# The convolution norm's sums of squares ahead of the last value tile, its root under that tile

### What does this kernel compute?

```python
z = a * jax.nn.sigmoid(g)
z = depthwise_conv(z, w_dw) + b_dw
mu = jnp.mean(z, axis=-1); var = jnp.mean(jnp.square(z - mu), axis=-1)
y = silu((z - mu) * lax.rsqrt(var + EPS) * ln_g + ln_b)
...
s = einsum(q, keys) * scale;  p = softmax(s)
w = p[:, :, 0] - lam * p[:, :, 1];  out = einsum(w, vals)
```

### Which lines change?

The sums of squares run on PE in one piece before the last value tile. ACT takes their root before it copies that tile, and then evaluates one element with Exp into a scratch column. The attention's part on PE begins with the scores of units 0 and 1, one behind the other. `root_of` leaves the attention's loop.

```diff
-            def gemm_M(bank, H, L, tts, halfway=None):
+            def gemm_M(bank, H, L, tts, ahead_of={}):
...
-                    if halfway and tt == tts // 2:
-                        halfway()
+                    if tt in ahead_of:
+                        ahead_of[tt]()
...
-                gemm_M(d_bank, hH, hL, 4, lambda: column_sums(
-                    lambda k: zc[:, k, 0:TX], CT, TX, psum[:, 6, :], "zc_ready"))
-
-                def z_square_sum(k):
-                    pe.wait_ge(zsq_ready, t.next("zsq_ready"))
-                    last = mm(psum[:, 7, 0:TX], ones, zsq[:, k, 0:TX], start=k == 0, stop=k == CT - 1)
-                    if k == CT - 1:
-                        last.then_inc(sums, t.one("sums"))
+
+                def z_sums():
+                    column_sums(lambda k: zc[:, k, 0:TX], CT, TX, psum[:, 6, :], "zc_ready")
+
+                def z_square_sums():
+                    column_sums(lambda k: zsq[:, k, 0:TX], CT, TX, psum[:, 7, :], "zsq_ready")
+
+                gemm_M(d_bank, hH, hL, 4, {2: z_sums, 3: z_square_sums})
...
                 moved_a()
-                z_square_sum(0)
                 moved_d()
                 scores(0)
-                for k in range(1, CT):
-                    z_square_sum(k)
                 scores(1)
                 keep_warm(8 if segs == 2 else 3, 5)
...
+                        if c == 3 and tt == 3:
+                            root_of(psum[:, 7, :], TX, CONV_W, eps6)
+                            f(osq_row[:, 0:1], eps6, ACT.Exp)
                         t.up("g")
                         act.wait_ge(gemm_done, t.at("g"))
                         f(val[:, tt, c * CC:c * CC + CC], psum[:, (bank + tt) % DB, 0:CC], ACT.Copy).then_inc(d_free, 1)
...
-                    if i == 0:
-                        root_of(psum[:, 7, :], TX, CONV_W, eps6)
```

### What did one profiled run look like?

How to read it: one execution, slowest core, us unless ns; L and a number is a source line. 1 busy time by engine, 2 the same in 40 slices (tenths; PEclk the granted TensorE clock), 3 DMA queues, 4 the chain that set the end, 5 groups by cost and what they waited for, 6 DMA issues and landing times.

```text
span 2103.5 us, 36156 instructions
## 1 busy us (share of the span) xinstructions
PE 2028.7 (96%) x13906; PEld 1791.6 (85%) x13906; DVE 1360.9 (65%) x2114; ACT 1019.0 (48%) x2014; POOL 162.6 (8%) x174
## 2 busy tenths in 40 slices
PE   6999998999999999999998999999999999999998
PEld 5899666888788888879966999999998999888997
DVE  5699687435556555577976667776666555786555
ACT  5475575314432232267556454445833544675443
POOL 0000000000010000100000002223030111000110
PEclk9999999999999999999999999999999999999999
DMA  7322364222222222223245545554312455444553
GB/s 285 121 83 99 120 241 181 93 88 100 80 100 88 92 100 100 100 89 143 91 164 226 180 154 180 181 191 181 111 41 81 160 185 194 180 161 142 190 187 120
DMA packets 40895, 294.54 MB, mean 140 GB/s; under 512 B 4544, under 2 KB 4544, under 8 KB 5456
## 3 DMA queue, kind: packets, MB, share of 16 engines
q1 hardware_dynamic: 40464, 290.73, 38.1%
q0 software_dynamic: 320, 2.26, 0.3%
HBM read 291.93 MB, written 1.05 MB: 139 GB/s over the span
## 4 chain that ended last, share of the span: by engine, by line
PE 87%; DVE 5%; ACT 4%; issue 1%; DMA 1%; SPq 0%; DVEq 0%; ACTq 0%
PE psum L650 21%; PE psum L648 21%; PE psum L649 21%; PE psum L1012 3%; PE psum L1016 3%; PE psum L1013 3%; PE psum L1219 2%; PE psum L886 2%; DVE weights_lo L1956 2%; PE psum L688 1%; PE psum L789 1%; PE psum L689 1%; PE psum L690 1%; PE psum L908 1%; ACT weights_hi L1358 1%
## 5 line engine op out<-in xcount | busy, mean ns | idle before, releaser
L1956 DVE TENSOR_TENSOR weights_lo<-raw_weights,weights_hi 128x2048 fp32r<-128x2048 f32 x225 | 512.6, 2290 | 175.4 <-ACT weights_hi L1358 175.0
L1358 ACT ACTIVATE weights_hi<-raw_weights 128x2048 fp32r<-128x2048 f32 x225 | 429.1, 1910 | 166.0 <-DMA raw_weights<-in_weights 144.8
L2035 DVE SCALAR_TENSOR_TENSOR xT<-psum,mods,xT 128x256 f32<-128x256 f32 x408 | 181.1, 479 | 201.2 <-PE psum L650 197.8
L650 PE MATMUL psum<-h_lo,weights_hi 128*128 128x512 f32 (+1 forms) x832 | 280.0, 337 | 0.0
L649 PE MATMUL psum<-h_hi,weights_lo 128*128 128x512 f32 (+1 forms) x832 | 279.1, 336 | 0.0
L648 PE MATMUL psum<-h_hi,weights_hi 128*128 128x512 f32 (+1 forms) x832 | 278.6, 335 | 0.1
L2830 POOL TENSOR_TENSOR ffsq<-ff 128x256 f32<-128x256 f32 (+1 forms) x128 | 116.3, 910 | 1607.8 <-ACT ff L1445 1124.5
L648 PE MATMUL psum<-weights_hi,h_hi 128*128 128x256 f32 x704 | 197.6, 281 | 0.0
L650 PE MATMUL psum<-weights_hi,h_lo 128*128 128x256 f32 x704 | 195.7, 278 | 0.0
L649 PE MATMUL psum<-weights_lo,h_hi 128*128 128x256 f32 x704 | 195.7, 278 | 0.0
L648 PE MATMUL psum<-g_hi,weights_hi 128*128 128x256 f32 x688 | 193.7, 282 | 0.0
(11 more groups left out here) (423 smaller groups left out, 4279.7 us busy)
## 6 DMA issues: line engine op xcount, KB each, us to landing
raw_weights<-in_weights SPq DMA_DIRECT2D x273, 1024.0 KB, 4.8
staged_x<-in_x_rows SPq DMA_DIRECT2D x1, 2048.0 KB, 9.4
masks<-in_masks POOLq DMA_DIRECT2D x1, 1152.0 KB, 6.8
ln_rows<-in_ln_rows POOLq DMA_DIRECT2D x1, 1024.0 KB, 7.1
out<-outrow SPq DMA_DIRECT2D x4, 256.0 KB, 2.1
rows<-in_rows SPq DMA_DIRECT2D x1, 584.0 KB, 9.8
consts<-in_consts SPq DMA_DIRECT2D x1, 388.0 KB, 3.4
cols<-in_cols SPq DMA_DIRECT2D x1, 306.0 KB, 2.8
```

The source lines that it names most:

```text
L650: last = mm(out, *pair(wh, vl), start=False, stop=i == len(terms) - 1)
L1358: f(w_hi[:, s, :], raw[:, s, :], ACT.Copy).then_inc(hi_done, 1)
L1956: tt_(w_lo[:, s, :], raw[:, s, :], w_hi[:, s, :].bitcast(F32), ALU.subtract).then_inc(lo_done, 1)
L2035: last = stt(xT[:, m, c], b[:, c], mods[:, l, which + m, v:v + 1], xT[:, m, c], ALU.mult, ALU.add)
```

### What were the times without the change?

| what | before |
|---|---|
| time, median of three | 2101.63 us |
| the profiled execution's own time | 2106.15 us |
| its span | 2103.5 us |
| PE busy | 2028.7 us (96%) |
| DVE busy | 1360.9 us (65%) |
| ACT busy | 1019.0 us (48%) |
| granted PE clock, 229.2 to 245.0 us (layer 0, attention opens) | 0.91 |
| granted PE clock, 1075.0 to 1085.0 us (layer 1, attention opens) | 1.00 |

### What was expected?

PE was taken to bound the kernel on average, with the chain leaving it where the change acts. Layer 0's 1.9 + 1.6 = 3.5 us and layer 1's 0.5 us gave 2101.6 - 4.0 = 2097.6 us, 2095.0 to 2100.3 in 8 of 10.

### Did it help?

The edit hardly moved the run time (-0.27%).

The changed kernel took 2097.55 us (median of 22 runs, 2092.63 to 2101.27) and the kernel before, in as many runs beside it, 2102.76 us (2100.08 to 2106.53). The ratio is 0.9973 with a 95% interval of 0.9967 to 0.9979: 0.27% faster, 5.7 us of 2102.76 (4.4 to 6.9).

The account below looks back on a forecast made before the run.

Parts of the forecast that it names:

- How much of the 3.25 us arrives: Layer 0's opening: root and table loads leave the loop, but behind a later start the third exponential pair gains 1.9 us.
- The clock at the opening: Layer 0, from unit 4's scores: with idle mostly gone PE's clock should stay up, worth about 1.6 us.
- Layer 1: Ahead of unit 4's scores: the modulation pair starts about 0.6 us later, PE's own order takes over; gain about 0.5 us.
- The gains should last to the end: Behind both layers' openings the chain runs on PE, so the gains last; sum 4.0 us.
- The root needing its table and delaying the last tile's copy: Last value tile: table loads delay copy and unit 0's scores, clock drops anyway, ending at 2103 us; slower given 0.03.
- the two chances near one half: Whole kernel: faster by over 0.2% (below 2097.4 us) 0.47, within 0.2% 0.50.

### Why was the prediction right about the opening and short of the gain?

The main cause of the measured 5.7 us (0.27%) is that the root and the two table loads around it, 1.28 + 0.69 + 1.28 = 3.25 us, no longer stand between ScalarE's exponentials at the opening of layer 0's attention. With the root put back into that place (and its one-element Exp gone), the sums and scores kept where the change has them, the kernel took 1.0009 of the time before (1.0000 to 1.0019): the whole gain was gone. Of the 6.03 us by which the traces of layer 0's attention differ, 1.85 us are the wait itself and the rest is PE's clock: 1.62 us at the opening, 2.56 us at and behind a later wait for the convolution branch's SiLU. With the root left where it was and both of PE's waits filled with matmuls that nothing reads, the same stretch was 4.24 us shorter.

The attention runs in units (a head and 128 queries each); the scores of the fifth, unit 4, are the first that waited behind the root. Modulation pairs are groups of 32 small matmuls that fill PE's order between units.

- **How much of the 3.25 us arrives.** Forecast 1.9 us, since the sums ahead of the last tile make the attention start later and both pairs of exponentials then stand behind that start. Measured, counted from the sums of `zc`: the first scores start 3.23 us later (forecast about 3) and unit 4's scores 1.85 us sooner. The step held.
- **The clock at the opening.** Forecast 1.6 us: in the trace of before PE idles 3.22 us ahead of these scores and runs at the lower of its two levels behind it, 1.88 us for matmuls that take 1.13 us at the upper one. Measured 1.62 us, twice: as the rest of the 3.47 us by which the first modulation pair comes sooner, and alone, when ten matmuls that nothing reads filled that wait in the kernel before. The step held. That the sizes agree so closely is in part luck: in two other traces with the root in its old place and PE left idle there, the drop at the opening cost 2.2 us. The Trainium skill, TensorE: Matmul & The Clock Gate, section What's actually happening, has the clock at half rate as the idle state and activity as what lifts it; the trace agrees, 0.91 granted over the opening (229.2 to 245.0 us) before and 1.00 after.
- **Layer 1.** Forecast 0.5 us, because the modulation pair ahead of unit 4's scores starts later and PE's own order takes over. The mechanism was right and the size was not: the pair starts 1.07 us later, not 0.6, and the gain is 0.15 us (0.90 us and 0.32 us in a second trace).
- **"The gains should last to the end", sum 4.0 us.** The gains lasted, but the sum lacked a term, and this is the step that failed. It rested on the chain running on PE behind both openings; in layer 0 PE waits 2.8 us once more, for the SiLU and its table loads. There the clock drops in the kernel before and not in the changed one: 12.24 against 9.93 us between the modulation pairs around it, 2.31 us. (In two other traces with the drop it cost 1.6 us.) The trace of before showed the price, 2.08 us for score matmuls behind that wait and 1.13 us elsewhere; it was not read, because no edit touches that place. Filling that wait in the kernel before with matmuls that nothing reads took the drop away, with 9.95 us between the pairs. The time fell by 0.1% (ratio 0.9990, 0.9981 to 0.9999), but 1.3 us of this lies in a shorter wait for weights, so the stretch is the evidence and not the time.
- **The root needing its table and delaying the last tile's copy**, the way to the slower side, did not occur: no load ahead of the root, and 0.53 us of slack ahead of the copy.

So the forecast of 4.0 us lies below the 4.4 to 6.9 us measured, and of the two chances near one half the smaller one came, a gain of over 0.2% (0.27%, 0.21 to 0.33). That 2097.6 us agrees with the measured 2097.55 us is in part luck, as two misses cancel: the gain was too small, and it was taken off 2101.6 us, the median of three runs, and the median of 22 runs of the same kernel is 2102.76 us.

What stays open is why the changed kernel keeps the clock at the SiLU. It is not the clean opening by itself: with the opening's clock repaired in the kernel before, the SiLU still had the drop (11.55 us between the pairs). The wait is 2.79 to 2.80 us long in all five traces where it was left alone; three had the drop (before, root put back, opening kept busy) and both of the changed kernel had none. Two traces are few, and a chance in their favour isn't ruled out, though the measured gain is larger than the 3.6 us of the opening and layer 1 together. The granted clock averaged over a whole execution points the same way: it was below 0.988 in 1 of 34 executions of the changed kernel, in 6 of 12 with only the opening kept busy, and in 29 of 49 of the kernel before. These averages don't show the place, and other stages vary too (1200 to 1300 us: 0.97 in the trace before, 1.00 in the one after).

### What carries over to other kernels?

A function from another table set in the middle of a loop costs its own time and two loads, and here it was cheaper under a matmul tile where the engine waited anyway; ask which table stands at the new place before counting on it. When an engine's wait of some 3 us leaves the matmul engine idle, price the slow matmuls behind it as well as the wait, in every stretch where the trace shows them, not only in the one that is edited. Moving work ahead of a pipeline's start delays that start: of 3.25 us freed in layer 0, 1.85 us arrived, and of 3.03 us in layer 1 (1.28 + 0.47 + 1.28), 0.15 us.

### What did the runs show of the hardware?

- Equal waits gave unequal clocks. Behind 2.8 us of idle PE at the SiLU the same matmuls took 2.08, 1.77 and 1.80 us in three traces and 1.13 us in two.
- Ten small matmuls with no reader, 2.40 us in a wait of over 3 us, saved 1.62 us behind it and delayed nothing: unit 4's scores begin 22.50 us after the sums of `zc` with them and without, and take 1.13 us instead of 1.88 us.
- A switch of table cost 1.28 us and hardly more: in the trace with the root put back, the load at 238.72 us is followed by the root at 240.02 us, and the load at 240.72 us by the next exponential at 242.02 us. The Trainium skill, ScalarE: Activation LUTs, section What ACT_TABLE_LOAD costs, adds a drain and comes to about 2.66 us for a switch; here the measured 1.30 us from start to start decides.
- All four kernels with extra matmuls in one or both of PE's waits reach the first product of the convolution's output 10.8 to 10.9 us after the last modulation pair starts, the four others 12.1 to 12.3 us. It lies in the transfer of the weight chunk, as the chain of the changed kernel shows,

```profile
325.94 8.20 DMA raw_weights<-in_weights
334.16 1.92 ACT weights_hi L1355
336.10 2.29 DVE weights_lo L1954
```

and that of the same kernel with the SiLU kept busy:

```profile
325.33 6.71 DMA raw_weights<-in_weights
332.06 1.92 ACT weights_hi L1358
334.01 2.29 DVE weights_lo L1957
```

The rates are alike: 2.91 MB moved in the 8.20 us (355 GB/s) and 2.31 MB in the 6.71 us (344 GB/s), so the longer transfer had more traffic of others beside it. Why there is less of it in those four kernels was not tried. It means that about 1.3 us of what they gained is not the clock's.
